# Eight units of tail attention inside the first segment's steps, a later place for VectorE's up-tile blocks, and a pacing constant of zero

## The diff under test

The four head pairs of the tails' attention become eight units (30 key blocks, both heads each). Their scores, bias sums, exponentials and values stand at given steps of the first segment, with banks 6 and 7 for scores and spare columns of banks 4 and 5 for values; a unit's weights for the values matmul are 128 columns wide (16 used). The common stop of the engines ahead of the tails is gone. In the last pass, UH, TOT, CUM and REF come earlier, and the first exponentials of the key weights are formed there. The loads of K, V and Q for the first steps are issued before that pass ends; the 5.8 MB of down weights are loaded in eleven pieces at steps 42 to 82, not in one at the start of the steps. VectorE handles an up tile's pair at three steps behind, not two. REST, a cost of 1.5 behind each short chunk (OT, T, AT), in which `run_linear` returned early, becomes 0.

```diff
-REST = 1.5
+REST = 0.0
+H_SCORES = {-2: (0,), 0: (1,), 4: (2,), 8: (3,), 12: (4,), 16: (5,), 20: (6,), 24: (7,)}
+H_VALUES = {2: 0, 6: 1, 10: 2, 14: 3, 18: 4, 22: 5, 26: 6, 30: 7}
+H_SUM = {-1: 0, 1: 1, 5: 2, 9: 3, 13: 4, 17: 5, 21: 6, 25: 7}
+H_EXP = {2: 0, 6: 1, 10: 2, 14: 3, 18: 4, 22: 5, 26: 6, 30: 7}
+H_LOAD = {5: 4, 9: 5, 13: 6, 17: 7}
+WD_AT = tuple(range(42, 86, 4))
...
+    if last:
+        out += [("UH", 0)]
...
         if last:
-            out += [("UH", 0), ("QH", 0)]
+            out[-2:-2] = [("TOT", 0)]
+            out += [("QH", 0), ("CUM", 0), ("REF", 0)]
         out += [("M", t) for t in range(4)]
...
-        out += [("MH", 0), ("TOT", 0)] + [("A", t) for t in range(4)]
-        out += [("CUM", 0), ("AH", 0), ("REF", 0)]
+        out += [("MH", 0)] + [("A", t) for t in range(4)] + [("AH", 0)]
...
+            def h_scores(u):
+                hp, k0, b = u // 2, u % 2 * HB2, u % NKU
+                pe.wait_ge(s_kh[b], 16 * (u // NKU + 1))
+                if u:
+                    pe.wait_ge(s_sh, u)
                 for e in range(2):
+                    pe.matmul(bank(6 + e)[:, 0:HB2 * NT], lhsT=ident[:], rhs=MASKH[:, k0 * NT:(k0 + HB2) * NT],
+                              start=True, stop=False, skip_group_check=True)
+                for kb in range(HB2):
                     for e in range(2):
                         kr = slice(64 * e, 64 * e + 64)
+                        r = pe.matmul(bank(6 + e)[:, kb * NT:(kb + 1) * NT], lhsT=KU[b][kr, kb * 128:(kb + 1) * 128], rhs=QH[kr, hp, :],
                                       start=False, stop=True, skip_group_check=True)
                 r.then_inc(s_hqk, 1)
+            def h_values(u):
+                hp, half, b = u // 2, u % 2, u % NKU
+                pe.wait_ge(s_vh[b], 16 * (u // NKU + 1))
+                pe.wait_ge(s_ph, u + 1)
                 for e in range(2):
+                    for kb in range(HB2):
+                        r = pe.matmul(bank(4 + e)[:, 260:325], lhsT=PH[u % 2][:, e, kb * NT:kb * NT + 128],
+                                      rhs=VU[b][:, kb * VW + 65 * e:kb * VW + 65 * e + 65], start=False,
+                                      stop=half == 1 and kb == HB2 - 1, skip_group_check=True)
                 r.then_inc(s_hpv, 1)
...
             def normalise(m):
                 v.wait_ge(s_pv, st.last[m] + 1)
+                if m < 4:
+                    v.wait_ge(s_hpv, 2 * m + 2)
+                    v.tensor_copy(out=HACC[0:NT, m, :, :], in_=PSUM[0:NT, 2048:3072].rearrange("p (e c) -> p e c", e=2)[:, :, 260:325]).then_inc(s_hacc, 1)
...
-                while lin < plan.n and plan.fin[lin] <= s - (2 if plan.kinds[lin][0] == "UP" else 1):
+                while lin < plan.n and plan.fin[lin] <= s - (3 if plan.kinds[lin][0] == "UP" else 1):
...
+            for u in H_SCORES.get(-2, ()):
+                h_scores(u)
             for s in range(0, NST, 2):
                 if s + 2 < NST:
                     scores(s + 2)
                     scores(s + 3)
...
                     run_linear(s + 1)
+                if s in H_VALUES:
+                    h_values(H_VALUES[s])
+                for u in H_SCORES.get(s, ()):
+                    h_scores(u)
```

More of the change, by code:

```diff
@@ L206, in build_nc @@
     NPT, NKR, NVR, NPR, NQR = 6, 4, 4, 3, 3
-    NBH = 60
+    NBH, NHU, NKU = 60, 8, 4
+    HB2 = NBH // 2
     PV_LAG = 1
@@ L285, in build_nc @@
             OAH = DUMP[:, 0:512]
-        with contextlib.ExitStack() as eh:
[L288 to L296, removed]
+        PT = [T("PT%d" % i, [128, 2, SEG], BF16) for i in range(NPT)]
+        VP2 = [T("VP%d" % i, [128, 2, 4 * VW], BF16) for i in range(NPR)]
+        WG = [T("WG%d" % i, [128, 2, NB, 2], F32) for i in range(2)]
+        KR = [T("KR%d" % i, [128, 512], BF16) for i in range(NKR)]
+        VR = [T("VR%d" % i, [128, 4 * VW], BF16) for i in range(NVR)]
+        QR = [T("QR%d" % i, [128, SEG], BF16) for i in range(NQR)]
+        OB = [T("OB%d" % i, [128, 4, 512], BF16) for i in range(2)]
+        with contextlib.ExitStack() as eh:
+            T("PADH", [128, 464], BF16, eh)
+            KVU = [T("KVU%d" % i, [128, HB2 * (128 + VW)], BF16, eh) for i in range(NKU)]
+            KU = [KVU[i][:, 0:HB2 * 128] for i in range(NKU)]
+            VU = [KVU[i][:, HB2 * 128:] for i in range(NKU)]
+            SH = [T("SH%d" % i, [128, 2, HB2 * NT], F32, eh) for i in range(2)]
+            BH = [T("BH%d" % i, [128, 2, HB2, 8], F32, eh) for i in range(2)]
+            PH = [T("PH%d" % i, [128, 2, HB2 * NT + 112], BF16, eh) for i in range(2)]
             OBH = T("OBH", [128, 512], BF16, eh)
+            HACC = T("HACC", [128, 4, 2, 65], F32, eh)
+            HDEN = T("HDEN", [128, 8], F32, eh)
         WD = T("WD", [128, NCH, D], BF16)
         ACTT = T("ACTT", [128, NCH + 2, SEG], BF16)
-        DUMPT = T("DUMPT", [128, D], BF16)
-        OB = [T("OB%d" % i, [128, 4, 512], BF16) for i in range(2)]
         HT = T("HT", [128, 8, SEG], BF16)
@@ L311, in build_nc @@
         WR = T("WR", [128, 4, 2048], BF16)
-        KR = [T("KR%d" % i, [128, 512], BF16) for i in range(NKR)]
-        VR = [T("VR%d" % i, [128, 4 * VW], BF16) for i in range(NVR)]
-        QR = [T("QR%d" % i, [128, SEG], BF16) for i in range(NQR)]
+        DUMPT = T("DUMPT", [128, D], BF16)
         HB = [Y[i][:, :].bitcast(BF16) for i in range(4)]
@@ L365, in build_nc @@
         s_adone = S("front_done")
-        s_kh = [S("kh_in%d" % i) for i in range(3)]
-        s_vh = [S("vh_in%d" % i) for i in range(3)]
+        s_kh = [S("kh_in%d" % i) for i in range(NKU)]
+        s_vh = [S("vh_in%d" % i) for i in range(NKU)]
         s_hqk, s_bh, s_sh, s_ph, s_hpv = S("hqk"), S("hbias"), S("hscore"), S("hexp"), S("hpv")
-        s_obh, s_oht, s_outth = S("obh"), S("oht"), S("outth")
+        s_hacc, s_hden, s_obh, s_oht, s_outth = S("hacc"), S("hden"), S("obh"), S("oht"), S("outth")
         s_k = [S("k_in%d" % i) for i in range(NKR)]
@@ L481, in ring_copied, with load_u @@
                 sp.wait_ge(s_empty[n % N_ABANK], n // N_ABANK + 1)
[L483 to L486, removed]
+            def load_u(u):
+                b, hp, k0 = u % NKU, u // 2, u % 2 * HB2
+                if u >= NKU:
+                    sp.wait_ge(s_hpv, u - NKU + 1)
+                sp.dma_start(out=KU[b], in_=ksc[hp][:, k0 * 128:(k0 + HB2) * 128]).then_inc(s_kh[b], 16)
+                sp.dma_start(out=VU[b], in_=vsc[hp][:, k0 * VW:(k0 + HB2) * VW]).then_inc(s_vh[b], 16)
             g = 0
@@ L503, in sync_engine @@
                     sp.wait_ge(s_full, fr.ring[(14, "VT", 0)] + 1)
-                    load_h(0)
-                    load_h(1)
+                    for u in range(NKU):
+                        load_u(u)
                 def background():
@@ L574, in load_q @@
                 sp.dma_start(out=QR[m % NQR][:, :], in_=qsc[m % 4][:, (m // 4) * SEG:(m // 4 + 1) * SEG]).then_inc(s_q[m % NQR], 16)
+            sp.wait_ge(s_full, fr.ring[(15, "QH", 0)] + 1)
+            for n in range(NKR):
+                load_k(n)
+            load_q(0)
+            for n in range(NVR):
+                load_v(n)
+            for m in range(1, NQR):
+                load_q(m)
+            sp.wait_ge(s_trev, fr.tr[(15, "A", 3)] + 1)
+            sp.dma_start(out=oasc[:, :, 7 * SEG:8 * SEG].rearrange("h p t -> p h t"), in_=ASTG[:]).then_inc(s_ast, 16)
+            sp.wait_ge(s_kst, 16 * 16)
+            sp.wait_ge(s_vst, 16 * 16)
+            sp.wait_ge(s_qst, 16 * 8)
+            sp.wait_ge(s_ast, 16 * 8)
+            sp.wait_ge(s_adone, 4)
             def load_x(i, h):
@@ L613, in load_w, with load_first @@
                     wq[0] += n
[L615 to L630, removed]
+            def load_first(z):
+                if z == 0:
+                    load_w(0)
+                elif z == 1:
+                    load_oa(0)
+                elif z < 4:
+                    load_x(0, z - 2)
+                for i in range(8 if z == 4 else 0):
+                    sp.dma_start(out=X[1][2 * i:2 * i + 2, 3, :], in_=x_d[2 * i * SEG + 510:2 * i * SEG + 512, :]).then_inc(s_xh, 16)
             def store_out(i, t):
@@ L638, in sync_engine @@
             for s in range(NST + 1):
+                if s in H_LOAD:
+                    load_u(H_LOAD[s])
+                if s in H_FIRST:
+                    load_first(H_FIRST.index(s))
+                if s == WD_AT[0]:
+                    sp.wait_ge(s_outth, 1)
+                if s in WD_AT:
+                    k = 2 * WD_AT.index(s)
+                    sp.dma_start(out=WD[:, k:k + 2, :].rearrange("p c n -> p (c n)"), in_=wdsc[:, k * 1024:(k + 2) * 1024]).then_inc(s_wd, 16)
                 if s < NST:
@@ L707, in ht_copy, with weights, softplus @@
                 tr_copy(m, HTA[p % 2][:, :, t * 128:(t + 1) * 128], b16)
+            def weights(m):
+                i = m // 4
+                a.wait_ge(s_wgd, m + 1)
+                w = WG[m % 2][:, :, 0:8 * i + 8, :]
```

(163 more changed lines are left out.)

24 lines of the change are left out of this document (3 added, 21 removed).

## The program it belongs to

```python
h = rms_norm(x, norm_mix_g[l]); z = h @ w_in[l]          # u_a, v_a (gelu), q_b, k_b, v_b, f_logit
out_a = spatial_gating(u_a, v_a, ...)
out_b = forgetting_attention(q_b, k_b, v_b, f_logit)     # softmax(q k^T/8 + c[t] - c[s]) v, causal, c = cumsum(log sigmoid f)
x = x + concat([out_a, out_b]) @ w_out[l]
x = x + conv_ffn(rms_norm(x, norm_ffn_g[l]), ...)        # up -> causal depthwise conv, width 3 -> silu gate -> down
return rms_norm(x, norm_final_g)
```

## Baseline

| what | value |
|---|---|
| time, median of 3 runs | 2542.52 us (2540.99 to 2545.18) |
| the profiled execution: its time, its span | 2541.64 us, 2540.1 us (slowest core; others from 2525.4) |
| PE, PEld, DVE, ACT busy | 2310.8 (91%), 1126.1 (44%), 1881.4 (74%), 1806.2 (71%) us |
| DMA | 383.84 MB, mean 151 GB/s |
| chain that ended last | PE 60%, DVE 17%, issue 13%, ACT 5%, DMA 2% |
| ScalarE's exponentials, L926, x1152 | 1077.2 us busy, 988 ns each |
| VectorE's third tap of an up tile, L1269, x308 | 158.4 us busy, idle before it 114.9 us, 114.5 of it until ScalarE's copy AG, L899 |

### Profiler output for the unedited kernel

How to read it: one execution, slowest core, us unless ns; L and a number is a source line. 1 busy time by engine, 2 the same in 40 slices (tenths; PEclk the granted TensorE clock), 3 DMA queues, 4 the chain that set the end, 5 groups by cost and what they waited for, 6 DMA issues and landing times.

```text
span 2540.1 us, 65774 instructions; the slowest of 8 cores (2525.4 to 2540.1 us)
## 1 busy us (share of the span) xinstructions
PE 2310.8 (91%) x21518; PEld 1126.1 (44%) x21518; DVE 1881.4 (74%) x3468; ACT 1806.2 (71%) x2417; POOL 300.5 (12%) x386
## 2 busy tenths in 40 slices
PE   5899999986789999999999999899989999998997
PEld 2444444445445444444444444344444444444443
DVE  5777777763579958786787588768777886788696
ACT  4576666623778877788787788678888887876462
POOL 1000000000001001110120022012201220221241
PEclk9999999977989999999999999999999999999998
DMA  9889998667335323343344244333443333333231
GB/s 276 241 226 273 281 276 262 217 230 253 95 101 160 126 91 120 121 146 107 116 133 144 85 130 129 134 95 118 133 132 116 130 120 122 114 126 118 84 100 67
DMA packets 233960, 383.84 MB, mean 151 GB/s; under 512 B 18832, under 2 KB 181136, under 8 KB 230432
## 3 DMA queue, kind: packets, MB, share of 16 engines
q1 hardware_dynamic: 233344, 379.04, 48.1%
q10 hardware_dynamic: 288, 0.59, 0.1%
HBM read 318.09 MB, written 61.47 MB: 149 GB/s over the span
## 4 chain that ended last, share of the span: by engine, by line
PE 60%; DVE 17%; issue 13%; ACT 5%; DMA 2%; SPq 1%; DVEq 1%; ACTq 0%; POOL 0%; POOLq 0%; PEldq 0%
PE PS L1727 18%; PE PS L1640 10%; PE PS L1737 10%; PE PS L1618 9%; PE PS L1684 4%; PE PS L1460 3%; ACT PT L926 3%; PE PS L1465 1%; DVE VP L1185 1%; DVE Y L1247 1%; DVE ACTT L1256 1%; DVE LNS L1020 1%; DVE LNS L1018 1%; DVE SQ L1019 1%; PE PS L1590 1%
## 5 line engine op out<-in xcount | busy, mean ns | idle before, releaser
L926 ACT ACTIVATE PT<-PS 128x1024 bf16<-128x1024 f32 (+3 forms) x1152 | 1077.2, 988 | 259.7 <-PE PS L1618 230.8
L1727 PE MATMUL PS<-HT,WR 128*128 128x512 bf16 x2816 | 736.0, 386 | 23.4 <-ACT AG L899 9.9
L1640 PEld LDWEIGHTS PS<-VP,PT 128*128 128x128 bf16 x8832 | 383.6, 99 | 350.3 <-issue 224.4
L1411 POOL COPY AG<-AHALO 128x2 f32<-128x2 f32 x352 | 250.7, 725 | 2077.9 <-PE PS L1727 1148.2
L1640 PE MATMUL PS<-VP,PT 128*128 128x65 bf16 x8832 | 470.9, 196 | 19.8 <-DVE OB L1204 19.4
L1185 DVE TENSOR_TENSOR VP<-VR,WG 128x1040 bf16<-128x1040 bf16 x288 | 355.4, 1237 | 126.6 <-PE PS L1640 119.2
L1618 PE MATMUL PS<-QR,KR 64*128 64x512 bf16 (+2 forms) x2304 | 365.7, 381 | 58.6 <-ACT PT L926 55.1
L1727 PEld LDWEIGHTS PS<-HT,WR 128*128 128x128 bf16 x2816 | 235.7, 99 | 218.6 <-issue 46.5
L1737 PE MATMUL PS<-WD,ACTT 128*128 128x512 bf16 x1232 | 320.8, 384 | 0.0
L1460 PE MATMUL PS<-WIN,HTA 128*128 128x512 bf16 (+1 forms) x1600 | 268.5, 320 | 5.6 <-DVE SQ L1098 5.2
L1283 DVE SCALAR_TENSOR_TENSOR Y<-AG,WC,Y 128x512 f32<-128x512 f32 x332 | 257.0, 779 | 0.0
(11 more groups left out here) (199 smaller groups left out, 1980.9 us busy)
## 6 DMA issues: line engine op xcount, KB each, us to landing
WR<-wusc SPq DMA_DIRECT2D x176, 512.0 KB, 3.8
VR<-vsc SPq DMA_DIRECT2D x288, 130.0 KB, 3.3
KR<-ksc SPq DMA_DIRECT2D x288, 128.0 KB, 3.2
XA<-x SPq DMA_DIRECT2D x15, 2048.0 KB, 15.2
WST<-w_up SPq DMA_DIRECT2D x44, 512.0 KB, 9.1
WR<-wosc SPq DMA_DIRECT2D x16, 1024.0 KB, 5.9
X<-x SPq DMA_DIRECT2D x16, 1024.0 KB, 7.1
out<-X SPq DMA_DIRECT2D x32, 512.0 KB, 3.0
```

Source lines behind the costliest of these rows:

```text
L926: a.activation(out=PT[s % NPT][:, :, d * 128:512], in_=sc[:, :, d * 128:512], func=AF.Exp).then_inc(s_exp, 1)
L1411: p.tensor_copy(out=AG[u % 4][:, 0:2], in_=AHALO[:, x, y, 2 * i:2 * i + 2]).then_inc(s_hal, 1)
L1640: r = pe.matmul(PSUM[:, o:o + 65], lhsT=PT[s % NPT][:, e, q * 128:(q + 1) * 128], rhs=VP2[n % NPR][:, q // 2, (kb % 4) * VW + 65 * e:(kb % ...
L1727: r = pe.matmul(b, lhsT=WR[:, q % 4, k * 256 + y * 128:k * 256 + (y + 1) * 128], rhs=HT[:, k, :], start=(k == 0), stop=(k == 7))
```

## Measured

The edit saved 1.6% of the run time.

| kernel | time, us | ratio to before, 95% interval |
|---|---|---|
| before | 2542.44 (median) | 1 |
| the change | 2503.18 (median) | 0.9842 (0.9822 to 0.9861) |

The kernel is 39.3 us faster, where 21 us were forecast. The profiled execution of the change took 2501.21 us, and its slowest core's span is 2499.7 us. In some executions the cores of one half of the chip, or of both, show a lower granted clock and take longer; the medians count these executions too, so a "mean core span" over halves without it stands beside them, and the one kernel with a single execution free of it has no median.

A forecast was written before the change was run, and what follows sets the result against it. It took tails and first segment as latency-bound, then TensorE as the bound of the merged stretch and later steps. Savings of 17 + 1.5 + 3, about 21 us, gave 2521 us, range 2505 to 2534.

The forecast's parts named there:

- The tails, forecast 18.5 us: Tails' attention and first segment sharing one stretch, 74 us against 90.8, 17 saved; earlier TOT, CUM and REF another 1.5.
- the merged stretch: Tails' attention and first segment together, bound by TensorE: 74 us against 90.8 us one after the other.
- 40 us for eight units of tail attention: Tails' attention in the first segment: about 4.5 us a unit, taken as 5 for wider weights and issue gaps.
- 28 us for the attention of 32 steps: First segment's 32 steps: about 28 us, their exponentials' own time; the units' exponentials hide.
- 6 us for waits at the end of each head pair: Tails' four head pairs: values bank freed only after the unit's matmuls and a copy more, some 6 us together.
- The start of the steps: Last pass before the steps: earlier TOT, CUM and REF save 1 or 2 us, VectorE's M and A chain still ending it.
- The steps behind, forecast 3 us: The 1,100 steps after the first segment, TensorE the bound: no pauses and VectorE's later place together gain 3 us.
- The pauses: Steps behind: without them the pace is 1.8% slower per step and some waits go; gain within the 3 us.
- strongest rival: Eight groups of transposes: two chunks each wait 2.4 us for their bank, 38 us lost, about 2559 us; slower 0.04.

## Review

### Why the prediction named the direction and missed the size

**Main cause.** The kernel went from 2542.4 to 2503.2 us, 39.3 us faster, where 21 us (2505 to 2534) had been predicted. Some 22 us come from running the tails' attention inside the first segment's steps, and some 17 from giving VectorE's up-tile blocks a place one step later in its program. The first half is shown by a kernel with the tails' move alone, 2521.6 us. The second is shown by adding the later place to it, with the pauses behind short chunks (REST) left as they were: 2506.6 us in one execution, and a mean span of the cores down from 2511.4 to 2494.0 us.

**The tails, forecast 18.5 us, measured 22.** The prediction read the stretch rightly as bound by latency: 90.8 us for tails and first segment one after the other, in which TensorE was busy for 60.6. It put the merged stretch at 74 us, and it took 69.4. Its terms were 40 us for eight units of tail attention, 28 us for the attention of 32 steps, and 6 us for waits at the end of each head pair.
- The wait at the four head pairs for the bank of values and one more copy was put at 6 us. The three within the stretch took 2.0 us of waiting, as VectorE had nothing else in front of the copy: it stood idle for the units' matmuls (12.3 us in all). This is the term that was too large.
- The units came out near their term: TensorE was busy for 32.5 us with their work in the stretch, and 6.1 us of gaps fell within their values matmuls. The values of the last unit, 2.0 us, fell behind the end of the stretch.
- The attention of the steps kept TensorE busy for 21.7 us, and 6.8 us of gaps fell between its matmuls; the prediction had reached its 28 us from ScalarE's exponentials, so that this agreement is partly luck.

TensorE's waits from 551 to 622 us, after the change ("issue" is time in which it waited for nothing that the profile shows; here it makes up 13.1 us):

```profile
PE PS L1635 <- issue: 6.1, 2, 4.1
PE PS L1682 <- issue: 5.7, 3, 2.3
PE PS L1682 <- DVE OB L1245: 2.0, 3, 0.9
PE PS L1667 <- issue: 1.1, 1, 1.1
```

The prediction gave a unit 5 us rather than 4.5 for wider weights, 128 columns in place of 16, and for issue gaps. It was the gaps; the width cost nothing that the traces show. These are the values matmuls of the kernel before and after in windows where TensorE was granted half its clock (0.50, which is 1.2 GHz), 57 and 58 ns each:

```profile
595.72 4.90 PE L1590 MATMUL PS<-VH,PH 128*16 128x65 bf16 x86 [4.17 <-issue]
```
```profile
579.70 3.49 PE L1635 MATMUL PS<-KVU,PH 128*128 128x65 bf16 x60
```

At the full 2.4 GHz a unit's 60 took 2.0 us, 33 ns each.

The Trainium skill's page "TensorE: Matmul & The Clock Gate", section "LDWEIGHTS (loading the stationary operand)", has the time of a weight load grow with its columns. The recorded times do not bear that out here: the median load of 16 columns is recorded at 93 ns and of 128 at 99 ns, and the measurement decides.

The start of the steps came 2.8 us sooner, where 1 to 2 were given, since the cumulative sums no longer stood there: in the kernel before the chain of waits ran from TOT at 546.8 us through their matmuls to REF at 554.1, and after it the first scores wait for a copy by ScalarE (OUTTH).

A part of the tails' gain can come from the order of the loads. In the kernel before, the 5.8 MB of down weights went out ahead of the first segment's K and V, and the chain of waits had 13.0 us for a load of V behind them: it landed 0.8 us after they did, where the median load of V in the whole kernel took 3.3 us. With only those weights moved to steps 42 to 82, the kernel before took 2536.5 us, 5 to 7 us less. The chain had another 9.6 us for a load of the tails' K at 574.9 us; after the change TensorE waits for no load in the stretch. What that was worth was not tried apart. The prediction saw VectorE's 6.5 us of waiting for V but gave the load order no term. The 13.0 us fit a small load that waits behind a large one issued ahead of it on the same queue. The Trainium skill's page "DMA: Bandwidth & Descriptors", section "Two DMAs through the same engine are not ordered", agrees as far as starts go: descriptors of one queue on one DMA engine start in order.

**The steps behind, forecast 3 us, measured 17 to 18.6. This is the step that failed.** It took TensorE for the bound with 40.6 us of waits for ScalarE's exponentials, and gave the later place and the pauses 3 us together, without a wait of its own for the later place. It left out the order of VectorE's program. An up pair's block takes VectorE 4.8 us without a wait, and at two steps behind VectorE came to many of them too early: it stood for 112 to 115 us in all before the third tap until ScalarE had copied the tile, and whatever stood behind in its program stood too. In five of the 32 head pairs the block stood just ahead of the eviction of the values, and TensorE waited 1.0 to 1.9 us at each.

Those five waits, 6.8 us in sum, are the plainest loss, but not the main one. With the tails moved, moving these five blocks alone gave 8.4 us by the mean span of the cores (2511.8 us); moving all others and leaving these five gave 15.8 us (2506.1), although TensorE's waits for evictions were still 19.0 us; moving all gave 17.4. The two parts sum to more than the whole, so they replace each other in part, and what goes with the larger part is that VectorE's idle time before the third tap drops from 113 to 60 us.

How it reached TensorE can be read in part. The steps behind the first segment were 18.8 us shorter when all but the five blocks were moved, as a mean over six cores, and half of that, 9.6 us, is TensorE's idle time: its waits for ScalarE's copies of the up tiles fell from 17.3 to 13.2 us and those for the exponentials from 45.1 to 42.0. The other half, 9.2 us, is the busy time of the same 15,988 matmuls, at a granted clock of 0.981 rather than 0.974, and stands in no row of waits. Between the kernels before and after it is 10.6 us of idle and 10.2 us of busy time, at 0.979 rather than 0.974. Why ScalarE's results came sooner once VectorE no longer stood, and what set the clock, was not tried apart and stays open.

**The pauses.** REST was a cost of 1.5 behind each short chunk, in which the projections paused. The prediction had the pauses go with a small gain, and had as its strongest rival a queue of short chunks at their two banks that would cost 38 us. The gain depends on where VectorE's blocks stand. With the blocks at two steps behind, taking the pauses out gave 7.9 us (2521.6 to 2513.7). With the blocks at three it gave nothing: the mean spans of the cores are 2494.0 and 2494.6 us. The plan gives a reason, though it was not tried apart: the new pace, 1.9% slower per step by the plan (the prediction has 1.8%), shifts every chunk, and by the plan only two blocks, not five, then stand just ahead of an eviction; TensorE waits 1.8 and 1.6 us there, and its waits for evictions of values fall from 20.2 to 11.1 us. The rival's queue formed only a little: from 650 us on, TensorE's waits for the copies of the transposes (HT), by ScalarE and VectorE together, were 22.7 us after and 18.4 before, 4 us more and not the 38 us of the rival.

### What to carry to other kernels

An engine that is busy for 74%, as VectorE is here, can still hold up the bound one if it runs a fixed program: look at what it waits for at the head of its order, and what stands behind that. Put a block that needs another engine's result late enough that the result is there when it comes up, and put short evictions ahead of long blocks. Two edits that both shift phases, such as a pace and a lag, have to be timed apart and together, since their gains may be the same gain. And a wait that goes from the trace is not yet time won: here 7.0 us fewer of one wait came with 4.0 us more of another, so read the engine's whole idle time, its busy time and its clock.

### What was not expected of the hardware

- Matmuls of 65 columns with new weights each time took 57 ns with weights 16 columns wide and 58 ns with 128, at the same granted clock of 0.50.
- Two TensorE gaps within the units' values matmuls have no releaser, only "issue"; this is the longer one:

```profile
569.68 1.26 PE L1635 MATMUL PS<-KVU,PH 128*128 128x65 bf16 x20 [4.07 <-issue]
```
  They cost 6.1 us of the 69.4; with four more such gaps of over 1 us between the steps' own matmuls it is 12.9 us, most of the 15.2 us in which TensorE was idle there. The core's DMA engines were busy for 81 to 97% of the time in five of these six gaps and for 8% in the last, and for 70% over the stretch, so the loads alone do not account for them. Their cause is not known.
- VectorE keeps to the order of its program. With the tails moved only, an eviction of head pair 13 stood behind a block and began at 966.48 us, 3.7 us after the matmuls that it needed had ended, and TensorE waited 1.88 us for it. With every block one step later it began 0.2 us after them, and TensorE did not wait. The Trainium skill's page "TensorE: Matmul & The Clock Gate", section "Architectural detail: the array is 16× 32×32, not 1× 128×128", calls the queues of ScalarE and VectorE strict FIFO, and the trace agrees.
